# Shifting TensorE's operand buffers to one common place modulo 256 bytes in a two-block transformer kernel

## The chip, the cores and the metric

The kernel runs on 1 core of one Trainium2 chip. The metric is the device time of one execution in microseconds (us). TensorE is PE below (PEld is its loading of the stationary operand), VectorE is DVE, ScalarE is ACT, GpSimd is POOL and SyncE is SP. All arithmetic has float32 inputs and outputs, one batch of 256 tokens of width 1024.

## The reference, cut to what matters

Two blocks follow each other. The first has two layers of attention (three kinds beside each other) and a gated feed-forward part; the second has one layer of four recurrent or attention branches and a mixture of 16 experts.

```python
def hybrid_layer(x, c, ...):                       # two of these
    mod = jax.nn.silu(c) @ ada_w + ada_b
    h = rms_norm(x, norm_mix_g) * (1 + sc_m) + sh_m
    proj = h @ w_in                                # split into three attentions and their gates
    ...
    merged = (jax.nn.sigmoid(ga) * (o_na @ w_br_na) + jax.nn.sigmoid(gb) * (o_mla @ w_br_mla)
              + jax.nn.sigmoid(gc) * (o_gqa @ w_br_gqa))
    x = x + g_m * (merged @ w_out)
    h = rms_norm(x, norm_ffn_g) * (1 + sc_f) + sh_f
    gate, up = jnp.split(h @ ffn_w_gate_up, 2, axis=-1)
    x = x + g_f * ((jax.nn.silu(gate) * up) @ ffn_w_down)

def second_block(x, ...):
    h = mixer(x, w_in, ...)                        # rg-lru, gated delta rule, stick breaking, gla
    x = layer_norm(DN_ALPHA * x + h, ln1_g, ln1_b)
    h = moe(x, ...)                                # 16 experts, 2 per token
    x = layer_norm(DN_ALPHA * x + h, ln2_g, ln2_b)

def moe(x, ...):
    for e in range(N_EXPERTS):
        h = jax.nn.silu(x @ w_gate[e]) * (x @ w_up[e])
        y = y + combine[..., e:e + 1] * (h @ w_down[e])
```

## The kernel before

Every large product is made of rounded parts. A float32 operand is held as a pair: a high part rounded to the type `float32r`, and a low part that is the rest. A product of 128 rows is then three matmuls in `float32r`, high by high, high by low and low by high, which add into one PSUM bank. `products` (L443 to L460) writes these three in a loop over the chunks of 128 of the contraction, eight for a width of 1024, so 24 matmuls follow each other without a wait. The profile calls all of them L459.

The tokens' pairs are `hT_pair` (`hP` in the code, the normed tokens, turned), `merge_pair` (the attentions' outputs and the merged ones), `ffnh_aT` (the feed-forward part's hidden values), `mixer_pair`, `gathered_pair` and `hT_pair` again (the tokens gathered for experts 8 to 15 and 0 to 7), `expert_hidden_T` and `gather_table` (hidden values of even and of odd experts). The weights' pairs are the slots of a ring: `layer_split` in the first block, `split_w` in the mixer, `expert_split` in the experts. SP loads a unit of 1 MB into a raw slot (`layer_raw`, `raw_w`, `expert_raw`), ACT rounds it into the high half of a pair slot (L172), DVE subtracts into the low half (L184), and PE uses the pair and gives the slot free.

Each matmul has a stationary operand of 128 columns, which is loaded first, and a moving operand of 64 to 512 columns. In the profile's names the moving operand stands first: `bank<-layer_split,hT_pair ... 128x256` moves 256 columns of weights past 128 stationary columns of tokens (kind "tok" in `products`), and `bank<-hT_pair,split_w` moves tokens past stationary weights. Experts move 512 columns of weights (L2465 for gate and up, L2482 for down), the feed-forward part's down product too (L1894). The load of the next stationary operand (PEld) runs while the matmul before it streams.

The order on each engine is written out by hand. In the first block the projection's and the attention's steps are woven: matmuls of the next weight units fill the time in which a softmax is computed. In the feed-forward part and in the experts nothing is woven in but a few transposes. In the mixer a branch's recurrence runs on DVE and ACT while `products` of later units go on beside it (L349, `woven`).

Of the kernel before, what the change touches and what calls it, by code (L numbers as in the profile page):

```python
# [20 lines left out]
P = 128  # L21
# [70 lines left out]
def new_sem(nc, name):  # L92

    return nc.alloc_semaphore(name + LAYER[0])
# [131 lines left out]
def program(nc, A, OUT):  # L226
    es = ExitStack()
    with es:
        def sb(name, shape, stack=es, dtype=FP):
            return stack.enter_context(nc.sbuf_tensor(name + LAYER[0], shape, dtype))  # L230
# [10 lines left out]
        def const(name):  # L241
            at, n = layout[name]
            if at < first_width:
                return cst[:, at:at + n]
            return tables["second"][:, at - first_width:at - first_width + n]

        ident, ones = const("ident"), const("ones")
        x = sb("x", [P, TILES, D])
        hT = sb("hT", [P, KD, S])
        hP = sb("hT_pair", [P, 2, KD, S], dtype=FR)  # L250
        rstat = sb("rstat", [P, 8])
        half_neg = sb("half_neg", [P, 64])
        half_set = new_sem(nc, "half_set")
        strips_written = new_sem(nc, "na_strips_written")
        strips = nc.dram_tensor("na_bias_strips", [DEPTH, 64, 4, 7 * 64], FP, kind="Internal").ap()
# [343 lines left out]
        def split_fm(tag, src, pair, chunks):  # L599

            hi_done = new_sem(nc, f"{tag}_hi")
            n = chunks // 4
            with nc.Block() as block:
                @block.scalar
                def _(act):
                    for b in range(4):
                        nc.scalar.activation(pair[:, 0, n * b:n * b + n, :], src[:, n * b:n * b + n, :],
                                             ACT.Copy).then_inc(hi_done, 1)

                @block.vector  # L610
                def _(dve):
                    for b in range(4):
                        dve.wait_ge(hi_done, b + 1)
                        nc.vector.tensor_tensor(pair[:, 1, n * b:n * b + n, :], src[:, n * b:n * b + n, :],
                                                pair[:, 0, n * b:n * b + n, :].bitcast(FP),
                                                ALU.subtract)
# [111 lines left out]
        def hidden_index(first, blocks):  # L728

            def gu(n, up):  # L730
                return first + (up if n == 0 else 3 * n - 1 + up)

            def dn(n):
                return first + (3 * n + 4 if n < blocks - 1 else 3 * n + 2)

            return gu, dn
# [1311 lines left out]
        def second_part():  # L2048
# [69 lines left out]
            with ExitStack() as st:  # L2118
                raw_w, split_w = sb("expert_raw", [P, 5, UNIT], st), sb("expert_split", [P, 4, 2, UNIT], st, FR)
                ring = Ring(nc, "experts", raw_w, split_w, expert_units)  # L2120
                comb, rest = (sb(name, [P, TILES, N_EXPERTS], st) for name in ("combine", "combine_rest"))
                member = sb("group_member", [P, TILES, 4], st)
                most = sb("most_tokens", [P, 1], st)
                most_int = sb("most_tokens_int", [1, 1], st, mybir.dt.int32)
                key = sb("slot_key", [P, TILES, 4], st)
                final = FinalNorm(raw_w, len(expert_units))
                with ExitStack() as s1:
                    xP = sb("x3_pair", [P, 2, TILES, D], s1, FR)
                    G = sb("gather_table", [P, TILES, 4, P], s1, FR)
                    scratch = sb("silu_hidden", [P, D], s1)  # L2130
                    g_ready, combined = new_sem(nc, "route_tables_out"), Count(nc, "route_combined")
                    route = routing(ring, comb, member, key, rest, most, most_int, xP, G, s1, ln_rows, scratch, g_ready, combined)
                    routed_experts(ring, comb, xP, G, s1, scratch, route, g_ready, combined, final)
                n_most = nc.values_load(most_int[0:1, 0:1], min_val=0, max_val=S)

                with nc.If(n_most > P):
                    for engine in (nc.tensor, nc.vector, nc.scalar, nc.gpsimd, nc.sync):
                        engine.nop()
                    ring = Ring(nc, "dense", raw_w, split_w, dense_units)
                    split_fm("x3_split", hT, hP, KD)  # L2140
                    gated_hidden("dense", ring, hidden_index(0, n_hidden), n_hidden, lambda n, t: rest[:, t, n // per:n // per + 1])
                    scaled_add("rest", 1.0)
                    final.again(sb("rest_norm_junk", [P, D], st))
                nc.end_ifs()

        def scaled_add(tag, factor):
            step = Count(nc, f"{tag}_added")
            with nc.Block() as block:
                @block.vector  # L2150
                def _(dve):
                    for q in range(4):
                        t, cut = q // 2, slice((q % 2) * 512, (q % 2) * 512 + 512)
                        signal(nc.vector.scalar_tensor_tensor(x[:, t, cut], x[:, t, cut], factor, ps[4 + q][:, :],
                                                              ALU.mult, ALU.add), step)
# [126 lines left out]

        def routing(ring, comb, member, key, rest, most, most_int, xP, G, st, ln_rows, scratch, g_ready, combined):

# [55 lines left out]
            def vector(dve):  # L2340
# [42 lines left out]
                for t in range(TILES):  # L2383
                    for g in range(GROUPS):
                        ins = v.tensor_scalar(G[:, t, g, :], const("slot"), key[:, t, g:g + 1], None, ALU.is_equal)  # L2385
                ins.then_inc(g_ready, 1)
# [18 lines left out]

        def routed_experts(ring, comb, xP, G, st, scratch, route, g_ready, combined, final):

            v, a = nc.vector, nc.scalar
            N, GROUPS, PER = N_EXPERTS, 4, N_EXPERTS // 4  # L2410
            other = sb("gathered_pair", [P, 2, KD, S], st, FR)
            gathered = (hP, other)
            GT = sb("scatter_table", [P, GROUPS, S], st, FR)
            w_slot = sb("slot_weights", [P, N], st)
            silu, act_ = scratch[:, 0:512], scratch[:, 512:1024]
            aT_ = (sb("expert_hidden_T", [P, 2, 4, P], st, FR), G)
            oP = sb("expert_out", [P, 2, D], st, FR)

# [313 lines left out]
        def mixer(ring, s1, U_A, U_QKV, U_GGATE, U_MERGE, U_SB, U_GLA, U_LGATE, U_BR, U_OUT, load_rows):  # L2733
# [136 lines left out]
            with ExitStack() as s2:  # L2870
                m, part = arena(6 * D, TILES, D), arena(8 * D, 512)
                step = Count(nc, "mixer_step")
                yP_ = sb("mixer_pair", [P, 2, 2, 4, S], s2, FR)
                yP = [hP[:, :, 4 * n:4 * n + 4, :] for n in range(2)] + [yP_[:, n, :, :, :] for n in range(2)]
                split = LateSplit(ring, U_BR, yT[2:4], yP[2:4])
                jobs = []
                for n in range(4):
                    for nb in range(2):
                        for t in range(TILES):
                            def out(src, n=n, nb=nb, t=t):  # L2880
                                at = (n % 2) * D + nb * 512
                                gate = (gates_01, gates_23)[n // 2][:, t, at:at + 512]
                                dst = m[:, t, nb * 512:nb * 512 + 512]
                                if n == 0:
                                    return v.scalar_tensor_tensor(dst, gate, 1.0, src, ALU.add, ALU.mult)
                                done(v, v.scalar_tensor_tensor(part[:, :], gate, 1.0, src, ALU.add, ALU.mult), step)
                                return v.tensor_tensor(dst, dst, part[:, :], ALU.add)

                            jobs.append(Job(U_BR + 2 * n + nb, "tok", t, 512, False, out, k=4, lhs=yP[n],
                                            unit_width=512, wait=split.wait(n)))  # L2890
                project("mixer_merge", ring, jobs, norm=split)
                jobs = []
                for nb in range(4):
                    for t in range(TILES):
                        cut = slice(nb * 256, nb * 256 + 256)

                        def out(src, t=t, cut=cut):
                            return v.scalar_tensor_tensor(x[:, t, cut], x[:, t, cut], 2 * ALPHA, src, ALU.mult, ALU.add)

                        jobs.append(Job(U_OUT + nb, "tok", t, 256, False, out))  # L2900
                project("mixer_out", ring, jobs, banks=4, norm=OnlyTurn(ring, Turn("mixer_T", m, hP), U_OUT),
                        extra={"sync": load_rows})
# [764 lines left out]
```

## Time and profile before

| what | value |
|---|---|
| median of 3 runs | 1793.5 us (1790.39 to 1795.96) |
| the profiled execution's own time | 1795.87 us |
| its span | 1794.2 us |
| PE busy, share of the span | 1600.5 us, 89% |
| PEld busy | 1447.5 us, 81% |
| DVE busy | 1223.8 us, 68% |
| ACT busy | 819.3 us, 46% |
| mean share of TensorE's clock granted | 0.948 |
| HBM read | 345.29 MB, 194 GB/s over the span |

Busy time of PE counts each matmul from its start to its last result, and several are under way at once. So how fast matmuls follow each other is not seen in the busy time or in the mean length of one; it is seen in how many start in a stretch. Where a row of the timeline says that n matmuls took t us, the distance between two starts is (t less the length of the last one) divided by (n - 1); this text calls it the spacing.

### The profile page before, as it was taken

The numbers are of one execution on the slowest core, as the hardware profiler recorded it, in microseconds if no ns is written. First come the engines' busy times: TensorE is split into PE (matmuls) and PEld (weight loads), VectorE is DVE, ScalarE is ACT, GpSimd is POOL, SyncE is SP. The second block draws the span as 40 slices with busy tenths as digits, with TensorE's granted clock in tenths as the row PEclk, the third lists the DMA queues.
The fourth block names the chain that finished last, engine by engine and source line by source line (L and its number), as shares of the span: only waits on it lengthen the run. The fifth ranks groups of instructions, "written<-read, shape, count | busy, mean of one in ns | idle before, by whom it ended". The sixth has DMA issues, their size and how long they took to land. (4 is left out here: it accounts for less than half of the span.)

```text
span 1794.2 us, 25495 instructions
## 1 busy us (share of the span) xinstructions
PE 1600.5 (89%) x10701; PEld 1447.5 (81%) x10701; DVE 1223.8 (68%) x1352; ACT 819.3 (46%) x952; POOL 43.1 (2%) x60
## 2 busy tenths in 40 slices
PE   2799998999899999899969898886788969999995
PEld 2789887999798988899959897875687767888884
DVE  4887586988757558666544875534565768898895
ACT  1345543433334553433423563224443346777774
POOL 0100000000010000000000000000000000000000
PEclk9999999999999999999979999987787989999998
DMA  8975445999844325567346463111131537999992
GB/s 307 314 239 164 142 133 184 357 323 320 277 138 141 118 71 165 200 212 235 118 127 197 132 187 118 47 48 36 59 118 36 194 129 255 368 351 363 363 355 120
DMA packets 226056, 348.05 MB, mean 194 GB/s; under 512 B 14612, under 2 KB 156672, under 8 KB 225808
## 3 DMA queue, kind: packets, MB, share of 16 engines
q1 hardware_dynamic: 225936, 346.36, 57.7%
q8 instruction: 86, 1.41, 0.3%
q14 instruction: 34, 0.28, 0.0%
HBM read 345.29 MB, written 1.97 MB: 194 GB/s over the span
## 5 line engine op out<-in xcount | busy, mean ns | idle before, releaser
L459 PE MATMUL bank<-layer_split,hT_pair 128*128 128x256 f32 (+2 forms) x4032 | 514.4, 287 | 30.5 <-DVE hT_pair L1031 20.8
L459 PEld LDWEIGHTS bank<-layer_split,hT_pair 128*128 128x128 f32 x4032 | 487.8, 191 | 44.3 <-issue 28.8
L184 DVE TENSOR_TENSOR layer_split<-layer_raw,layer_split 128x2048 fp32r<-128x2048 f32 x122 | 279.6, 2292 | 97.7 <-ACT layer_split L172 96.1
L172 ACT ACTIVATE layer_split<-layer_raw 128x2048 fp32r<-128x2048 f32 x122 | 233.6, 1915 | 189.6 <-PE bank L459 76.8
L184 DVE TENSOR_TENSOR expert_split<-expert_raw,expert_split 128x2048 fp32r<-128x2048 f32 x96 | 219.3, 2289 | 30.4 <-ACT expert_split L172 30.2
L172 ACT ACTIVATE expert_split<-expert_raw 128x2048 fp32r<-128x2048 f32 x96 | 183.7, 1918 | 58.9 <-PE bank L2465 32.9
L459 PE MATMUL bank<-split_w,hT_pair 128*128 128x256 f32 (+1 forms) x1248 | 178.6, 307 | 15.4 <-PEq L2699 5.0
L459 PEld LDWEIGHTS bank<-split_w,hT_pair 128*128 128x128 f32 x1248 | 168.1, 206 | 26.6 <-issue 19.9
L184 DVE TENSOR_TENSOR split_w<-raw_w,split_w 128x2048 fp32r<-128x2048 f32 x52 | 119.2, 2292 | 65.5 <-ACT split_w L172 64.9
L1894 PE MATMUL bank<-layer_split,ffnh_aT 128*128 128x512 f32 x528 | 127.0, 396 | 2.8 <-DVE ffnh_aT L1962 2.8
L172 ACT ACTIVATE split_w<-raw_w 128x2048 fp32r<-128x2048 f32 x52 | 99.4, 1912 | 61.9 <-PE bank L459 51.7
L459 PE MATMUL bank<-hT_pair,split_w 128*128 128x256 f32 x960 | 120.2, 286 | 5.0 <-DVE hT_pair L315 4.4
L459 PEld LDWEIGHTS bank<-hT_pair,split_w 128*128 128x128 f32 x960 | 117.7, 193 | 6.8 <-issue 5.5
L1894 PEld LDWEIGHTS bank<-layer_split,ffnh_aT 128*128 128x128 f32 x528 | 98.0, 188 | 25.8 <-DVE ffnh_aT L1962 3.3
L2465 PE MATMUL bank<-expert_split,hT_pair 128*128 128x512 f32 x384 | 92.5, 397 | 0.9 <-DVE gathered_pair L2577 0.9
L2465 PE MATMUL bank<-expert_split,gathered_pair 128*128 128x512 f32 x384 | 90.9, 392 | 0.0
L2465 PEld LDWEIGHTS bank<-expert_split,hT_pair 128*128 128x128 f32 x384 | 71.5, 188 | 18.0 <-ACT gathered_pair L2575 1.3
L2465 PEld LDWEIGHTS bank<-expert_split,gathered_pair 128*128 128x128 f32 x384 | 71.5, 188 | 15.0
L204 DVE SCALAR_TENSOR_TENSOR ada_acc<-layer_raw,silu_c,ada_acc 128x1024 f32<-128x1024 f32 x40 | 51.7, 1293 | 1.4
L1929 ACT ACTIVATE ffnh_aT<-bank 128x512 fp32r<-128x512 f32 x22 | 13.1, 597 | 79.9 <-PE bank L1882 79.9
L459 PE MATMUL bank<-layer_split,merge_pair 128*128 128x256 f32 x384 | 47.8, 284 | 0.4 <-DVE merge_pair L1765 0.4
L459 PEld LDWEIGHTS bank<-layer_split,merge_pair 128*128 128x128 f32 x384 | 46.7, 192 | 1.0 <-DVE merge_pair L1765 0.8
(466 smaller groups left out, 1860.2 us busy)
## 6 DMA issues: line engine op xcount, KB each, us to landing
layer_raw<-in_ada_w SPq DMA_DIRECT2D x48, 1024.0 KB, 6.7
layer_raw<-in_ffn_w_gate_up SPq DMA_DIRECT2D x44, 1024.0 KB, 5.8
raw_w<-in_w_in SPq DMA_DIRECT2D x40, 1024.0 KB, 5.3
layer_raw<-in_w_in SPq DMA_DIRECT2D x38, 1024.0 KB, 6.1
expert_raw<-in_w_gate SPq DMA_DIRECT2D x32, 1024.0 KB, 7.3
expert_raw<-in_w_up SPq DMA_DIRECT2D x32, 1024.0 KB, 7.5
expert_raw<-in_w_down SPq DMA_DIRECT2D x32, 1024.0 KB, 7.2
layer_raw<-in_ffn_w_down SPq DMA_DIRECT2D x22, 1024.0 KB, 5.1
```

Source lines behind the costliest of these rows:

```text
L172: self.nc.scalar.activation(self.pair[:, j % self.pairs, 0, 0:self.size[n]], self.raw[:, n % self.depth, 0:self.size[n]], ACT.Copy).then_i ...
L184: self.nc.vector.tensor_tensor(self.pair[:, j % self.pairs, 1, 0:self.size[n]], self.raw[:, n % self.depth, 0:self.size[n]], self.pair[:, ...
L204: self.nc.vector.scalar_tensor_tensor(acc[:, :], second, self.scale[:, 2 * q + 1:2 * q + 2], acc[:, :], ALU.mult, ALU.add).then_inc(self.l ...
L459: ins = nc.tensor.matmul(out, lhs, rhs, start=first and c == chunks[0] and tp + wp == 0, stop=last and c == chunks[-1] and tp == 1)
L1894: ins = nc.tensor.matmul(ps[4 + 2 * t + nb][:, :], self.aT[:, tp, c, t * P:(t + 1) * P], w[:, c, nb * 512:(nb + 1) * 512], start=n == 0 an ...
L1929: nc.scalar.activation(self.aT[:, 0, :, :].rearrange(flat), ps[2][:, :], ACT.Copy).then_inc(self.hi_out, 1)
L2465: ins = nc.tensor.matmul(ps[bank][:, :], gathered[e // PER // 2][:, tp, 4 * i + c, slot_cut(e // PER)], ring.view(u + i, wp, 4, 512)[:, c, :],
```

## The change

No instruction is added, removed or moved: on every engine the order is as it was, and only line numbers are 1 to 5 higher. What changes is where buffers begin. Five fillers that nothing reads or writes are allocated ahead of some buffers, `slot_weights` is allocated behind `expert_hidden_T` instead of ahead of it, and the scratch at the start of SBUF is 1024 bytes instead of 16384, which makes the room.

```diff
@@ program
         hT = sb("hT", [P, KD, S])
+        sb("offset_hT_pair", [P, 48])
         hP = sb("hT_pair", [P, 2, KD, S], dtype=FR)
         rstat = sb("rstat", [P, 8])
         half_neg = sb("half_neg", [P, 64])
+        sb("offset_rings", [P, 16])
@@ second_part
                     xP = sb("x3_pair", [P, 2, TILES, D], s1, FR)
+                    sb("offset_gather_table", [P, 32], s1)
                     G = sb("gather_table", [P, TILES, 4, P], s1, FR)
+                    sb("offset_scratch", [P, 32], s1)
                     scratch = sb("silu_hidden", [P, D], s1)
@@ routed_experts
             GT = sb("scatter_table", [P, GROUPS, S], st, FR)
-            w_slot = sb("slot_weights", [P, N], st)
             silu, act_ = scratch[:, 0:512], scratch[:, 512:1024]
             aT_ = (sb("expert_hidden_T", [P, 2, 4, P], st, FR), G)
+            w_slot = sb("slot_weights", [P, N], st)
             oP = sb("expert_out", [P, 2, D], st, FR)
@@ mixer
                 step = Count(nc, "mixer_step")
+                sb("offset_mixer_pair", [P, 8], s2)
                 yP_ = sb("mixer_pair", [P, 2, 2, 4, S], s2, FR)
@@ kernel
-    nc = bacc.Bacc("TRN2", target_bir_lowering=False, num_devices=1)
+    nc = bacc.Bacc("TRN2", target_bir_lowering=False, num_devices=1, dynamic_dma_scratch_size=1024)
```

The first byte of each buffer in its partition, from the built programs, and its rest modulo 256. Every slice of a pair that a matmul reads begins a multiple of 256 bytes behind its buffer's start, so the rest shown is that of each operand.

```
buffer                before            after
layer_split           102720, rest  64   87616, rest  64
split_w                88896, rest  64   73792, rest  64
expert_split          105280, rest  64   90176, rest  64
hT_pair                35712, rest 128   20544, rest  64
gather_table          187584, rest 192  172608, rest  64
expert_hidden_T       216960, rest 128  202048, rest  64
mixer_pair            204320, rest  32  189248, rest  64
merge_pair            208448, rest  64  193344, rest  64
ffnh_aT               224832, rest  64  209728, rest  64
gathered_pair         196416, rest  64  181568, rest  64
scatter_table         212800, rest  64  197952, rest  64
x3_pair               171200, rest 192  156096, rest 192
expert_out            221056, rest 128  206208, rest 128
```

Apart from `hT_pair`, `gather_table`, `expert_hidden_T` and `mixer_pair` the rest modulo 256 changes only for `rstat`, `half_neg` and `slot_weights`, which are small. `hT`, `x`, the raw slots, the constants and all work buffers of the branches keep theirs.

## Rows read from the trace of the kernel before

**Rows 1.** The page, first part: engine, busy us, share of the span, instructions.

```profile
PE 1600.5 (89%) x10701; PEld 1447.5 (81%) x10701; DVE 1223.8 (68%) x1352; ACT 819.3 (46%) x952; POOL 43.1 (2%) x60
```

**Rows 2.** By stage: stretch, length, busy PE, PEld, DVE, ACT, POOL; clock, DMA share, GB/s.

```profile
290.00:470.00 180.00, 176.37 (x1296) 165.01 (x1295) 150.32 (x117) 69.10 (x52) 0.00 (x0) 0.99 0.93 322
560.00:690.00 130.00, 127.26 (x907) 114.38 (x905) 80.37 (x129) 67.60 (x130) 0.00 (x0) 1.00 0.34 111
740.00:890.00 150.00, 150.00 (x1095) 139.87 (x1094) 85.52 (x59) 58.80 (x45) 0.00 (x0) 1.00 0.60 199
950.00:1100.00 150.00, 143.17 (x1159) 137.64 (x1158) 99.39 (x135) 78.60 (x97) 0.00 (x0) 0.99 0.54 166
1100.00:1450.00 350.00, 289.92 (x1876) 259.88 (x1875) 194.82 (x253) 123.63 (x144) 0.00 (x0) 0.85 0.24 76
1500.00:1765.00 265.00, 265.00 (x1180) 215.66 (x1179) 235.47 (x141) 193.05 (x129) 0.00 (x0) 1.00 0.98 355
```

**Rows 3.** PE's groups by shape: count, busy us, mean ns, idle before.

```profile
L459 PE MATMUL bank<-layer_split,hT_pair 128*128 128x256 f32 x3744 | 456.0, 282 | 28.1 <-DVE hT_pair L1031 20.8 <-DVE layer_split L184 5.0 <-ACT branch_gates L1306 2.3
L459 PE MATMUL bank<-split_w,hT_pair 128*128 128x256 f32 x1152 | 153.2, 296 | 10.4 <-PEq L500 3.4 <-ACT mixer_arena L2770 3.2 <-ACT merge_gates L2780 1.6
L459 PE MATMUL bank<-hT_pair,split_w 128*128 128x256 f32 x960 | 120.2, 286 | 5.0 <-DVE hT_pair L315 4.4 <-DVE split_w L184 0.6
L2465 PE MATMUL bank<-expert_split,hT_pair 128*128 128x512 f32 x384 | 92.5, 397 | 0.9 <-DVE gathered_pair L2577 0.9
L459 PE MATMUL bank<-layer_split,merge_pair 128*128 128x256 f32 x384 | 47.8, 284 | 0.4 <-DVE merge_pair L1765 0.4
L459 PE MATMUL bank<-layer_split,hT_pair 128*128 128x512 f32 x192 | 47.5, 400 | 1.9 <-DVE hT_pair L1759 1.9
L2482 PE MATMUL bank<-expert_split,gather_table 128*128 128x512 f32 x192 | 45.9, 395 | 0.0
L459 PE MATMUL bank<-split_w,hT_pair 128*128 128x512 f32 x96 | 25.4, 430 | 5.0 <-PEq L2699 5.0
```

**Rows 4.** PEld's groups: merge_pair and the experts (whole span), then layer_split,hT_pair, 331 to 345.2 us.

```profile
L459 PEld LDWEIGHTS bank<-layer_split,merge_pair 128*128 128x128 f32 x384 | 46.7, 192 | 1.0 <-DVE merge_pair L1765 0.8
L2465 PEld LDWEIGHTS bank<-expert_split,gathered_pair 128*128 128x128 f32 x384 | 71.5, 188 | 15.0
...
L459 PEld LDWEIGHTS bank<-layer_split,hT_pair 128*128 128x128 f32 x96 | 11.0, 188 | 0.0
```

**Rows 5.** The timeline of PE, four runs of 256 columns: start us, length us, group, count.

```profile
266.07 8.08 PE L459 MATMUL bank<-layer_split,merge_pair 128*128 128x256 f32 x66
302.19 9.59 PE L459 MATMUL bank<-layer_split,hT_pair 128*128 128x256 f32 x80
755.83 7.42 PE L459 MATMUL bank<-layer_split,hT_pair 128*128 128x256 f32 x64
959.39 20.42 PE L459 MATMUL bank<-hT_pair,split_w 128*128 128x256 f32 x172
```

**Rows 6.** PE's groups by shape, 300 to 400 us, then 800 to 900 us.

```profile
L459 PE MATMUL bank<-layer_split,hT_pair 128*128 128x256 f32 x572 | 67.7, 280 | 0.0
L1894 PE MATMUL bank<-layer_split,ffnh_aT 128*128 128x512 f32 x120 | 29.1, 398 | 0.0
...
L459 PE MATMUL bank<-layer_split,hT_pair 128*128 128x256 f32 x576 | 66.9, 277 | 0.0
L1894 PE MATMUL bank<-layer_split,ffnh_aT 128*128 128x512 f32 x134 | 32.4, 396 | 0.0
```

**Rows 7.** The chain that ended last, in the experts: start us, length us, what, count.

```profile
1511.73 5.59 PE bank L2465 x24
1517.33 5.60 PE bank L2482 x24
...
1639.47 5.59 PE bank L2482 x24
1645.06 5.46 PE bank L2465 x24
1650.95 5.49 PE bank L2465 x24
```

**Rows 8.** The page's DMA queues and issues: queue, packets, MB, share; then one issue group.

```profile
q1 hardware_dynamic: 225936, 346.36, 57.7%
...
layer_raw<-in_ffn_w_gate_up SPq DMA_DIRECT2D x44, 1024.0 KB, 5.8
```

## The prediction, as it was put on record

> **What bounds the kernel now.** I read the page first: PE is busy for 89% of the span, and the next engine for 68% [rows 1]. Busy PE is not PE at its peak, so the windows by stage come second. From 290 to 470 us and from 740 to 890 us (feed-forward parts) PE is busy for 176.4 of 180 and 150 of 150 us, and in the experts, 1500 to 1765, for 265 of 265; the woven attention stretch from 560 to 690 has 127.3 of 130. DVE is well below that except in the experts, where it has 235.5 of 265 and the DMA engines a share of 0.98. Only the mixer's later part, 1100 to 1450, leaves PE idle for 60 of 350 us [rows 2]. So where PE is full, the time is the number of matmuls times their spacing, and a change of the spacing goes straight into the span. The third view is therefore the one that gives spacings: runs in the timeline, and the chain.
>
> **Four spacings in the trace.** For 256 moving columns the runs in [rows 5] give:
> - `layer_split` past `merge_pair`, both with rest 64: (8.08 - 0.28) / 65 = 120.0 ns.
> - `layer_split` past `hT_pair`, rests 64 and 128: (7.42 - 0.28) / 63 = 113.3 ns in one run, (9.59 - 0.28) / 79 = 117.8 ns in another. The same shape and the same two buffers hold either spacing for dozens of matmuls.
> - `hT_pair` past `split_w`, rests 128 and 64: (20.42 - 0.28) / 171 = 117.8 ns.
>
> The lengths used for the last matmul are the groups' means [rows 3]. For 512 columns the chain gives 5.60 us from start to start for 24, so 233.3 ns, with `hT_pair` and the hidden buffers (rests 128 and 192 against 64), and 5.46 to 5.49 us, so 227.5 to 228.8 ns, with `gathered_pair` (64 against 64), the clock being 1.00 in all of it [rows 2, 7].
>
> So the trace of before already holds operands at a common place, and they say two different things: 512 columns run 5 ns faster there, 256 columns run 2 to 7 ns slower. In the 120 ns runs every stationary load takes 192 ns, in the 113 ns runs 188, in the experts' 227 ns runs 188 [rows 4]. I read this as the load of the next stationary operand and the streaming of the moving one getting in each other's way once per matmul or not, by how their starts stand to each other. With 512 columns the load has slack to be late in; with 256 columns it has nearly none. That the buffers' region is not what counts follows from the same table of addresses: `expert_hidden_T` and `mixer_pair` lie as high in SBUF as `merge_pair` and `gathered_pair`.
>
> The Trainium skill, page "TensorE: Matmul & The Clock Gate", section "Step-by-step: what each phase is for", says that loading the next tile's weights takes no SBUF read bandwidth from the running matmul. By that the change would give exactly nothing; the 192 against 188 ns and the three spacings of one shape speak against it in this kernel.
>
> **The change, part by part.** All terms are counts times a difference of spacing, at the profiled execution's 1795.9 us (span 1794.2), which is 2.4 above the median of the runs.
>
> *A, 256 columns of `layer_split` past `hT_pair`, 3744 matmuls [rows 3].* What is their mean spacing now? From 800 to 900 us 576 of them, 134 of 512 columns and some 28 small ones fill 100 us: (100 - 134 x 0.2275 - 4.3) / 576 = 113.2 ns. From 300 to 400: (100 - 120 x 0.2275 - 6.6) / 572 = 115.5 ns [rows 6]. (4.3 and 6.6 us are my estimates for the small ones, at about 0.11 us each and 0.43 for four wide ones.) I take 114.5, so reaching the 120.0 of `merge_pair` costs 5.5 ns each, with 4.5 and 6.7 as ends. Of the 3744, 44 units of gate and up weights [rows 8] at 48 matmuls are 2112, in stretches where PE never idles: 2112 x 5.5 = 11.6 us, all on the path. The other 1632 are in the projections and attention: 9.0 us. There PE is at 97 to 98% busy, but a semaphore wait shorter than a matmul's length does not show as idle, and part of a slower filler is absorbed by it. I take four fifths, 7.2 us.
>
> *B, `split_w` past `hT_pair`, 1152 matmuls [rows 3].* Their mean of 296 ns instead of 282 has stretches at the lower level of the clock in it (0.85 is granted in the mean from 1100 to 1450 [rows 2]), and I count nothing for those. At the higher level I take about 1000, by 5.5 ns 5.5 us. Before 1100 nearly all counts, behind it PE waits for the recurrences anyway for 60 us. I take 3.6 us.
>
> *C, `hT_pair` past `split_w`, 960 matmuls [rows 3].* From 117.8 to 120.0: 2.1 us, most of it in the full stretch around 960 us. I take 1.9.
>
> *D, 512 columns.* 16 runs of 24 of L2465 with `hT_pair` and 16 of L2482 (192 with `gather_table` [rows 3], as many with `expert_hidden_T`) go from 5.60 to about 5.48 us: 32 x 0.12 = 3.8 us less. DMA is at 355 GB/s and a share of 0.98 there, so it could eat a part of this; the second eight experts already run at the shorter spacing without a wait in the chain [rows 7], so I let it stand. The first block's 192 [rows 3] give 1.0 us; 96 of `split_w` past `hT_pair` and as many past `mixer_pair` lie where PE is partly idle, 0.5 us. Together 5.3 us less.
>
> *E, nothing.* The smaller scratch: all of the large traffic is issued by SP on one queue [rows 8], so no descriptor is written there. `slot_weights` is read as one column by DVE. ACT and DVE work between raw and pair slots, both of which keep rest 64. `merge_pair`, `ffnh_aT` and `gathered_pair` keep theirs. If DVE or ACT were slower at the new places of `hT_pair`, they have 20% and more of slack except in the experts.
>
> Sum: 11.6 + 7.2 + 3.6 + 1.9 - 5.3 = **+19.0 us**, so 1814.9 for an execution like the profiled one and **1812.5 us** against the median. Ends: at 4.5 ns, with half of the woven ones absorbed and all of D at 6.5, 9.5 + 3.7 + 2.5 + 1.0 - 6.5 = +10.2 (1804); at 6.7 ns with little absorbed and D cut to 3, 25.1 + 6.6 + 2.1 - 3.0 = +30.8 (1824).
>
> **The rivals.**
> 1. *Partly so.* A run keeps its spacing, as the 113.3 and 117.8 ns runs of the same two buffers show, so a common place may have a better state too that `merge_pair`'s 16 runs of 24 happened not to enter. Half of A to C then gives 12.2 - 5.3 = +6.9: 1800. Against it: `merge_pair`'s loads are 192 ns in the mean of all 384 [rows 4], and the 66 matmuls of [rows 5] hold 120.0 throughout.
> 2. *Only 512 columns react.* `merge_pair` differs from `hT_pair` in one more thing: its high and low halves are 4096 bytes apart, not 8192. If that makes the 120 ns, A to C are nothing and D is left: 1793.5 - 5.3 = 1788. It decides where the new `hT_pair` runs in the feed-forward part stay at 113 to 118 ns.
> 3. *The other side: a common place locks every run into its best state.* 256 columns all at 113.3: 3744 x 1.2 + 1152 x 1.2 + 960 x 4.5 = 4.5 + 1.4 + 4.3 = 10.2, and D 5.3: 15.5 less, 1778. For it: 512 columns do just that, and the change makes all pairs alike. Against it: the one 256-column pair that has a common place has the worst spacing of all.
> 4. *Nothing.* The rest modulo 256 is not what matters, but some finer or coarser step in the addresses that the change keeps or moves at random: 1793.5. For it: the two spacings of one shape in [rows 5] come without any difference of place. Against it: 512 columns sort by place without an exception in the rows. The Trainium skill's page named above would give this 1793.5 too, as two read ports that never meet.
>
> **How the numbers follow.** My forecast holds 0.62; rival 1 0.12, rival 2 0.11, rival 3 0.08, rival 4 0.07. A measurement of this kernel tells about 0.3%, 5.4 us, from no change. Slower: 0.62 + 0.12 = 0.74. Rival 2 is at -0.3% itself and splits: same 0.07 + 0.05 = 0.12, faster 0.08 + 0.06 = 0.14. The forecast's own range is 1803 to 1823. To leave out no more than two tenths, the range reaches over rivals 1 and 4: 1790 to 1822.
>
> **What would show it.** The timeline of the feed-forward part: 64 matmuls of `layer_split` past `hT_pair` would take (63 x 120) + 283 ns = 7.84 us instead of 7.42, their stationary loads 192 ns instead of 188, and the stretches 290 to 470 and 740 to 890 (some 1000 and 860 such matmuls at the density of [rows 6]) would be about 4.5 and 6 us longer, the first less for its size because it is partly at 117.8 now. In the experts all runs of 24 would take 5.46 to 5.49 us, those of L2482 too. `merge_pair` and `ffnh_aT` would be unchanged. I am wrong in A if the new `hT_pair` runs are not at 120; wrong only in the absorbed share if they are and the total is off; wrong in D if the first eight experts keep 5.60.

## The result, and the profile after

The change made the kernel slower: 1813.86 us median (1806.97 to 1817.71, 5 runs) against 1795.96 (1790.39 to 1799.27, 5 runs), a ratio of 1.0098 with a 95% interval of 1.0079 to 1.0117, so 14 to 21 us. The forecast was 1812.5 with a range of 1790 to 1822; it was made from the first three runs of the kernel before, whose median was 1793.5. The profiled execution after took 1816.28 us with a span of 1814.6, 20.4 more than the span before, at a granted clock of 0.947 against 0.948.

First come PE's groups by shape in the kernel after (count, busy us, mean ns, idle before). They answer to [rows 3].

```profile
L461 PE MATMUL bank<-layer_split,hT_pair 128*128 128x256 f32 x3744 | 476.5, 288 | 26.7 <-DVE hT_pair L1033 21.2 <-DVE layer_split L184 3.7 <-ACT branch_gates L1308 1.7
L461 PE MATMUL bank<-split_w,hT_pair 128*128 128x256 f32 x1152 | 158.0, 301 | 9.2 <-ACT mixer_arena L2774 3.1 <-ACT mixer_arena L2784 1.8 <-DVE split_w L184 1.7
L1896 PE MATMUL bank<-layer_split,ffnh_aT 128*128 128x512 f32 x528 | 126.9, 396 | 2.8 <-DVE ffnh_aT L1964 2.8
L461 PE MATMUL bank<-hT_pair,split_w 128*128 128x256 f32 x960 | 121.7, 289 | 4.5 <-DVE hT_pair L317 4.4
...
L2469 PE MATMUL bank<-expert_split,hT_pair 128*128 128x512 f32 x384 | 90.4, 392 | 0.9 <-ACT gathered_pair L2579 0.9
L461 PE MATMUL bank<-layer_split,merge_pair 128*128 128x256 f32 x384 | 47.8, 284 | 0.5 <-DVE merge_pair L1767 0.5
L461 PE MATMUL bank<-layer_split,hT_pair 128*128 128x512 f32 x192 | 46.6, 396 | 1.9 <-DVE hT_pair L1761 1.9
L2486 PE MATMUL bank<-expert_split,expert_hidden_T 128*128 128x512 f32 x192 | 45.2, 390 | 0.0
L2486 PE MATMUL bank<-expert_split,gather_table 128*128 128x512 f32 x192 | 44.8, 389 | 0.0
```

Busy time counts overlapping matmuls of a group once, so with the counts equal its difference is close to the sum of the differences of spacing. 256 columns of `layer_split` past `hT_pair` took 456.0 us and take 476.5, which is 5.5 ns for each of 3744. `split_w` past `hT_pair` went from 153.2 to 158.0 and `hT_pair` past `split_w` from 120.2 to 121.7. The untouched `merge_pair` stays at 47.8, and `ffnh_aT` at 126.9 where it had 127.0. The 512-column groups fall: 92.5 to 90.4, 47.5 to 46.6 and 45.9 to 44.8. So one change lengthens one width and shortens the other.

Three runs of the timeline of PE after (start us, length us, group, count) give the spacings themselves, as [rows 5] did.

```profile
258.97 16.20 PE L461 MATMUL bank<-layer_split,merge_pair 128*128 128x256 f32 x133
769.75 8.44 PE L461 MATMUL bank<-layer_split,hT_pair 128*128 128x256 f32 x69
974.74 25.84 PE L461 MATMUL bank<-hT_pair,split_w 128*128 128x256 f32 x214
```

The second is (8.44 - 0.28) / 68 = 120.0 ns where it was 113.3 or 117.8, the third (25.84 - 0.29) / 213 = 120.0 where it was 117.8, and the first has 120.6 with a short wait in it. The loads of the stationary operand take as long as `merge_pair`'s did before [rows 4]. This is PEld's group from 767.6 to 777.5 us after.

```profile
L461 PEld LDWEIGHTS bank<-layer_split,hT_pair 128*128 128x128 f32 x84 | 10.1, 192 | 0.0
```

The chain that ended last, after (start us, length us, what, count), answers to [rows 7]. Every run of 24 is at 5.44 to 5.49 us now, those of the down product too.

```profile
1536.13 5.49 PE bank L2469 x24
1541.63 5.44 PE bank L2486 x24
1547.07 5.44 PE bank L2469 x24
...
1644.42 5.44 PE bank L2486 x24
```

Last, where it comes in. I cut both traces at the same instructions: the feed-forward part's first and last down product, and the experts' first and last product. The rows are stretch, length, busy PE, PEld, DVE, ACT and POOL with counts, then clock, DMA share and GB/s. The counts show that a row of the one kernel holds the same work as that of the other. Before:

```profile
0.00:311.60 311.60, 256.69 (x1880) 238.38 (x1881) 219.10 (x286) 127.55 (x211) 17.77 (x26) 0.99 0.64 211
311.60:484.60 173.00, 171.59 (x1225) 158.28 (x1224) 144.62 (x113) 68.23 (x51) 0.00 (x0) 1.00 0.93 322
484.60:747.05 262.45, 241.30 (x1828) 225.13 (x1828) 169.20 (x243) 122.72 (x205) 16.32 (x21) 0.98 0.45 140
747.05:912.90 165.85, 164.44 (x1173) 152.16 (x1172) 92.75 (x68) 61.20 (x46) 0.00 (x0) 1.00 0.52 172
912.90:1494.25 581.35, 484.78 (x3353) 445.07 (x3352) 346.05 (x487) 235.90 (x296) 6.71 (x9) 0.87 0.36 113
1494.25:1777.00 282.75, 281.33 (x1248) 228.45 (x1248) 245.12 (x148) 198.96 (x135) 0.00 (x0) 1.00 0.93 336
```

After:

```profile
0.00:316.70 316.70, 263.22 (x1880) 245.53 (x1881) 219.19 (x286) 127.61 (x212) 17.93 (x26) 0.98 0.64 209
316.70:495.10 178.40, 176.99 (x1225) 163.75 (x1224) 145.28 (x113) 67.79 (x51) 0.00 (x0) 1.00 0.90 309
495.10:761.70 266.60, 245.21 (x1829) 229.43 (x1829) 169.85 (x243) 122.61 (x205) 16.60 (x21) 0.98 0.45 138
761.70:933.00 171.30, 169.89 (x1173) 157.63 (x1172) 92.96 (x68) 61.04 (x46) 0.00 (x0) 1.00 0.51 166
933.00:1519.10 586.10, 489.21 (x3353) 450.72 (x3352) 345.87 (x487) 235.87 (x296) 6.71 (x9) 0.87 0.36 112
1519.10:1797.40 278.30, 276.88 (x1248) 228.24 (x1248) 244.91 (x148) 198.74 (x135) 0.00 (x0) 1.00 0.94 341
```

The two feed-forward rows are 5.4 and 5.45 us longer, the mixer 4.75, the experts 4.45 shorter. The two woven stretches ahead of the feed-forward rows are 5.1 and 4.15 us longer, which makes the rest of the 20.4. Of the 3744 matmuls with 256 columns, each feed-forward row holds 864 and each woven one 1008; the first gate and up units lie ahead of the first down product and so in the woven rows. The first woven row has one thing more in it: TensorE was granted the lower of its two clock levels (1.2 against 2.4 GHz) for 13.7 us there after the change and for 6.8 us before, so not all of its 5.1 us need be spacing. In the second it was 10.2 us both times. DVE's and ACT's busy times are the same within 0.7 us in every row, so the difference comes from PE.

### The profile page after: what moved, and what is told of

It reads as the page before. It is cut to its first block and busy times, and to the rows that moved or that the text cites. A ratio compares the mean times of both kernels' runs of the same rounds, so it can differ in the third digit from the quotient of the medians.

```text
span 1814.6 us, 25495 instructions
## 1 busy us (share of the span) xinstructions
PE 1621.8 (89%) x10701; PEld 1475.3 (81%) x10701; DVE 1225.0 (68%) x1352; ACT 818.4 (45%) x952; POOL 43.6 (2%) x60
## 5 line engine op out<-in xcount | busy, mean ns | idle before, releaser
L461 PE MATMUL bank<-layer_split,hT_pair 128*128 128x256 f32 (+2 forms) x4032 | 533.9, 293 | 28.6 <-DVE hT_pair L1033 21.2
L461 PEld LDWEIGHTS bank<-layer_split,hT_pair 128*128 128x128 f32 x4032 | 508.3, 195 | 41.6 <-issue 29.3
L172 ACT ACTIVATE layer_split<-layer_raw 128x2048 fp32r<-128x2048 f32 x122 | 233.2, 1911 | 188.9 <-PE bank L461 87.7
L461 PE MATMUL bank<-split_w,hT_pair 128*128 128x256 f32 (+1 forms) x1248 | 182.9, 310 | 14.3 <-PEq L2703 5.0
L461 PEld LDWEIGHTS bank<-split_w,hT_pair 128*128 128x128 f32 x1248 | 172.8, 208 | 24.8 <-issue 15.9
L1896 PE MATMUL bank<-layer_split,ffnh_aT 128*128 128x512 f32 x528 | 126.9, 396 | 2.8 <-DVE ffnh_aT L1964 2.8
L461 PE MATMUL bank<-hT_pair,split_w 128*128 128x256 f32 x960 | 121.7, 289 | 4.5 <-DVE hT_pair L317 4.4
L461 PEld LDWEIGHTS bank<-hT_pair,split_w 128*128 128x128 f32 x960 | 119.4, 197 | 6.0 <-issue 5.6
L2469 PE MATMUL bank<-expert_split,hT_pair 128*128 128x512 f32 x384 | 90.4, 392 | 0.9 <-ACT gathered_pair L2579 0.9
L461 PE MATMUL bank<-layer_split,merge_pair 128*128 128x256 f32 x384 | 47.8, 284 | 0.5 <-DVE merge_pair L1767 0.5
L1569 ACT ACTIVATE probT<-bank 128x512 f32<-128x512 f32 x32 | 19.2, 599 | 63.1 <-PE bank L1402 63.1
```

Of the source, the lines that this page charges most:

```text
L172: self.nc.scalar.activation(self.pair[:, j % self.pairs, 0, 0:self.size[n]], self.raw[:, n % self.depth, 0:self.size[n]], ACT.Copy).then_i ...
L461: ins = nc.tensor.matmul(out, lhs, rhs, start=first and c == chunks[0] and tp + wp == 0, stop=last and c == chunks[-1] and tp == 1)
L1569: a.activation(probT[:, n % 2, :, :].rearrange("p k s -> p (k s)"), ps[2 + n % 2][:, :], ACT.Copy).then_inc(copied, 1)
L1896: ins = nc.tensor.matmul(ps[4 + 2 * t + nb][:, :], self.aT[:, tp, c, t * P:(t + 1) * P], w[:, c, nb * 512:(nb + 1) * 512], start=n == 0 an ...
L2469: ins = nc.tensor.matmul(ps[bank][:, :], gathered[e // PER // 2][:, tp, 4 * i + c, slot_cut(e // PER)], ring.view(u + i, wp, 4, 512)[:, c, :],
```

## The experiments

The theory on which the prediction stood: the distance, modulo 256 bytes, between where the moving operand and the stationary one begin sets the spacing of matmuls, and a common place is the worst for 256 columns and the best for 512. All kernels are the kernel before, with its scratch cut to 1024 bytes to have room, and buffers moved by fillers; the ring slots keep rest 64 in all but the last. Ratios are against runs of the kernel before on the same chip. "Mean spacing" below is worked out from the trace: the mean distance between the starts of successive matmuls of one group, at the full granted clock, with those left out that waited (more than 1.3 times the group's median).

### Only the scratch

```diff
-    nc = bacc.Bacc("TRN2", target_bir_lowering=False, num_devices=1)
+    nc = bacc.Bacc("TRN2", target_bir_lowering=False, num_devices=1, dynamic_dma_scratch_size=1024)
```

> The kernel before with only the scratch at the start of SBUF cut to 1024 bytes, so every buffer moves down by 15360 bytes (60 times 256) and keeps its rest modulo 256. Theory (the rest modulo 256 of moving against stationary operand sets the spacing, and nothing else in the addresses does): no change, ratio 0.998 to 1.002, layer_split past hT_pair at 113.3 and 117.8 ns, experts at 5.60 us with hT_pair. Rival (a coarser step of the addresses matters, or the scratch itself): spacings differ from those of before, ratio off by 0.3% or more.

1797.06 us against 1796.31, ratio 0.9996 (0.9976 to 1.0017). Mean spacing 114.3 ns for `layer_split` past `hT_pair` (114.35 before), 233.3 in the experts with `hT_pair` (233.3), 119.9 for `merge_pair` (119.9). One number moved: 5 of 38 groups of 24 of `hT_pair` past `split_w` ran at 113 instead of 118 ns, and the mean fell from 117.8 to 117.2. So moving all by 60 times 256 bytes, and the scratch itself, cost nothing, and a pair of buffers can hold either of two spacings without any difference of place.

### Only hT_pair at the common place

```diff
+        sb("offset_hT_pair", [P, 48])
         hP = sb("hT_pair", [P, 2, KD, S], dtype=FR)
...
         half_neg = sb("half_neg", [P, 64])
+        sb("offset_rings", [P, 16])
```

> Of the change only the place of hT_pair (rest 64 instead of 128; ring slots, hidden buffers and mixer_pair keep the rests of before). Theory: terms A, B and C in full and of D only the experts' first 16 runs, the first block's 192 and split_w's 96: +24.3 - 3.2 = +21 us, ratio 1.010 to 1.014, that is some 2 to 3 us slower than the whole change; hT_pair's 256-column runs at 120.0 ns, L2482 still at 5.60 us for 24. Rival (the other moved buffers carry part of the loss): ratio under 1.008.

1819.4 us, ratio 1.0125 (1.0104 to 1.0145): inside what was expected. So moving `hT_pair` alone brings the whole loss. `hT_pair`'s 256-column groups are at 119.7 to 120.0 ns, and the down products of the experts stay at 233.3 and 232.7. The whole change brought those to 227.6 and 226.7, which is worth 2.2 us for 384 matmuls. The two ratios, 1.0125 and 1.0098, have intervals that overlap, so that gain is read from the spacings and not from the time.

### hT_pair at four other places

The same two fillers with other sizes: 64 and 192 bytes for rest 192, 128 and 128 for rest 0, 224 and 32 for rest 96, 32 and 224 for rest 160.

> hT_pair with rest 192, that is 128 bytes from the slots' rest of 64, all else as before. Theory (256 bytes is the period): a spacing of its own, not that of the common place: layer_split past hT_pair between 113 and 118 ns, ratio 0.99 to 1.005, experts with hT_pair near 5.6 us (gather_table with rest 192 has 232 ns now). Rival (the period is 128 bytes): the same as a common place, 120.0 ns and ratio near 1.012, experts with hT_pair at 5.46.

> hT_pair with rest 0, 64 bytes below the slots' rest, all else as before. Theory (what counts is by how much the stationary operand is ahead of the moving one): with layer_split moving, hT_pair now stands where the weights stood for hT_pair past split_w, so those runs at 117.8 ns, and hT_pair past split_w in turn at 113.3 to 117.8 ns: +3744 x 3.3 = +12 us, +1152 x 3.3 = +4, -2, ratio about 1.006. Rival (only an exact common place is bad, any other place is alike): 113 to 118 ns mixed as before, ratio 0.998 to 1.002.

> hT_pair 32 bytes above the slots' rest (96 against 64), all else as before. Theory with steps of 64 bytes: rest 96 lies in the same 64 bytes as 64 does, so runs near 120 ns and a ratio near 1.012. Rival (a continuous distance): between 113 and 120, a ratio near 1.005.

> hT_pair 96 bytes above the slots' rest (160 against 64), all else as before. Theory with steps of 64 bytes: like rest 128, mean spacing of layer_split past hT_pair about 114.4 ns, ratio 0.998 to 1.002. Rival (a continuous distance): between rest 128 (114.4) and rest 192 (118.7), so about 116.5 ns and a ratio near 1.005.

PE's group of 3744 in each (busy us and mean ns, against 456.0 and 282 before and 476.5 and 288 after), first with rest 192, then 0, 96 and 160:

```profile
L461 PE MATMUL bank<-layer_split,hT_pair 128*128 128x256 f32 x3744 | 474.3, 287 | 27.9 <-DVE hT_pair L1033 20.7 <-DVE layer_split L184 5.5 <-ACT branch_gates L1308 1.8
```

```profile
L461 PE MATMUL bank<-layer_split,hT_pair 128*128 128x256 f32 x3744 | 462.6, 283 | 27.6 <-DVE hT_pair L1033 20.8 <-DVE layer_split L184 4.8 <-ACT branch_gates L1308 2.0
```

```profile
L461 PE MATMUL bank<-layer_split,hT_pair 128*128 128x256 f32 x3744 | 469.4, 285 | 26.8 <-DVE hT_pair L1033 20.7 <-DVE layer_split L184 4.4 <-ACT branch_gates L1308 1.8
```

```profile
L461 PE MATMUL bank<-layer_split,hT_pair 128*128 128x256 f32 x3744 | 469.1, 285 | 27.7 <-DVE hT_pair L1033 20.9 <-DVE layer_split L184 5.0 <-ACT branch_gates L1308 1.8
```

All mean spacings in one table. The distance is where the stationary operand begins less where the moving one does, modulo 256. With `hT_pair` stationary it is its rest less 64, with `hT_pair` moving it is 64 less its rest, so each kernel gives two distances.

| distance, bytes | 256 columns, `hT_pair` stationary, ns | 256 columns, `hT_pair` moving (past `split_w`), ns | 512 columns, experts, `hT_pair` stationary, ns |
|---|---|---|---|
| 0 | 119.8 (change) | 119.9 (change) | 227.6 (change; median 227) |
| 32 | 118.3 (rest 96) | | 233.1 |
| 64 | 114.35 (before) | 113.7 (rest 0) | 233.3 |
| 96 | 118.0 (rest 160) | | 234.0 |
| 128 | 118.7 (rest 192) | 119.4 (rest 192) | 232.7 (median 232) |
| 160 | | 119.9 (rest 160) | |
| 192 | 116.5 (rest 0) | 117.8 (before) | 230.0 |
| 224 | | 116.9 (rest 96) | |

| rest of `hT_pair` | 64 | 96 | 128 (scratch alone) | 160 | 192 | 0 |
|---|---|---|---|---|---|---|
| ratio | 1.0125 | 1.0088 | 0.9996 | 1.0106 | 1.0095 | 1.0031 |
| interval | 1.0104 to 1.0145 | 1.0057 to 1.0119 | 0.9976 to 1.0017 | 1.0074 to 1.0138 | 1.0071 to 1.0119 | 1.0014 to 1.0048 |

What follows. First, the sign of the distance counts in the mean: 64 bytes one way gives 114, the other way 116.5 to 117.8, and `hT_pair` moved to the other side of the slots exchanges the two, as expected for rest 0. But both signs hold the same two spacings and differ in how often: before, 29 of 151 groups of 24 of `layer_split` past `hT_pair` ran at 118 ns, with rest 0 it was 107 of 151, and 43 held 113. (The ratio of 1.006 expected for rest 0 was about twice what came, for this reason in part.) Second, three of my expectations fell. For rest 192 I had at most 1.005 and it is 1.0095: half the period away is nearly as bad as the common place, which is what the rival of a period of 128 bytes said for 256 columns; but that rival also wanted the experts at 227 ns, and they stay at 232 in the median. For rest 160 I had 114.4 ns and it is 118.0, so steps of 64 bytes are not the grain; 32 bytes change it. For rest 96 I had about 120 ns and a ratio of 1.012, with a rival of about 1.005; 118.3 ns and 1.0088 lie between the two, and no group of 24 of `layer_split` past `hT_pair` held 113. A smooth distance is not it either, since both neighbours of 64 are 4 ns worse. Of the eight distances tried for 256 columns one, 64 bytes, is good. Of the six tried for 512 columns 0 is the best and 192 lies between it and the rest. Buffers at other addresses agree with the table before the change: `expert_hidden_T` at distance 64 has 233.2 ns, `gather_table` at 128 has 232.5, and `mixer_pair` at 224, a seventh distance, has 233.3. For 256 columns the weights' slots stood at rest 64 in every kernel, so that the distance counts there, and not the place of `hT_pair` alone, rests on the two roles of `hT_pair` and on `merge_pair` below.

### Only merge_pair, away from the common place

```diff
+                sb("offset_merge_pair", [P, 16], st)
                 self.pair = sb("merge_pair", [P, 2, 2, 4, S], st, FR)
+                sb("offset_ffnh_aT", [P, 48], st)
                 self.aT = sb("ffnh_aT", [P, 2, 2, S], st, FR)
```

> Of the kernel before only merge_pair is moved, from the slots' rest of 64 to 128, the rest that hT_pair has there; its high and low halves stay 4096 bytes apart. Theory (place modulo 256 alone makes the 120 ns): its runs fall from 120.0 to the 113.3 or 117.8 ns of hT_pair, its stationary loads from 192 to 188 or a mix, about 2 us less in all, too little for one look at the time. Rival (the distance of its halves or its stage makes the 120): 120.0 ns as before.

One execution, 1794.01 us, which is too few to tell a difference in time. The run in its timeline of PE, and its PEld group:

```profile
257.75 16.82 PE L459 MATMUL bank<-layer_split,merge_pair 128*128 128x256 f32 x147
```

```profile
L459 PEld LDWEIGHTS bank<-layer_split,merge_pair 128*128 128x128 f32 x384 | 44.4, 188 | 1.1 <-DVE merge_pair L1767 0.9
```

(16.82 - 0.28) / 146 = 113.3 ns where [rows 5] had 120.0, and the loads take 188 ns where they took 192. The distance between its halves is still 4096 bytes. So it is the place, in both directions: a pair brought to the common place goes from 113 or 118 to 120, and one taken from it goes from 120 to 113.

The same trace shows how far a group moves with no change of its distance. `hT_pair` past `split_w` was not touched, and its busy time is 118.2 us where it was 120.2:

```profile
L459 PE MATMUL bank<-hT_pair,split_w 128*128 128x256 f32 x960 | 118.2, 285 | 5.1 <-DVE hT_pair L315 4.5 <-DVE split_w L184 0.6
```

15 of its 38 groups of 24 ran at 113 ns, none before, and its mean spacing is 116.0 where it was 117.8. So a difference of less than 2 ns between two rows of the table says little about the distance. For the sign of the 64 bytes it is still enough: over all kernels the large groups have 113.6 to 115.4 ns at distance 64 and 116.0 to 117.8 at 192.

### Each width its own place

`merge_pair` as in the experiment before; the expert slots, `gathered_pair`, `gather_table` and `expert_hidden_T` all at rest 128, where `hT_pair` is; `mixer_pair` at 64 like `split_w`. The core of the edit:

```diff
+                sb("offset_experts", [P, 16], st)
                 raw_w, split_w = sb("expert_raw", [P, 5, UNIT], st), sb("expert_split", [P, 4, 2, UNIT], st, FR)
...
+                    sb("offset_gather_table", [P, 32], s1)
                     G = sb("gather_table", [P, TILES, 4, P], s1, FR)
+                    sb("offset_scratch", [P, 32], s1)
...
-            w_slot = sb("slot_weights", [P, N], st)
             silu, act_ = scratch[:, 0:512], scratch[:, 512:1024]
             aT_ = (sb("expert_hidden_T", [P, 2, 4, P], st, FR), G)
+            w_slot = sb("slot_weights", [P, N], st)
```

> Each width gets the place that the spacings favour. 256 moving columns: tokens 64 bytes above the weights (hT_pair as before, merge_pair moved to rest 128). 512 columns: a common place (expert slots, gathered_pair, gather_table and expert_hidden_T all at rest 128 like hT_pair, mixer_pair at 64 like split_w). Theory: -2.1 us for merge_pair's 384 at 5.5 ns, -3.8 us for 32 runs of 24 in the experts, -0.3 for mixer_pair: -6.2 us, ratio 0.9965 (0.994 to 0.998), and more than 20 us faster than the change. Rival (DMA at a share of 0.98 holds the experts): 0.999.

1788.81 us (1783.09 to 1797.87, 12 runs) against 1794.17, ratio 0.9969 (0.9951 to 0.9988), as expected. PE's groups (count, busy us, mean ns, idle before):

```profile
L2470 PE MATMUL bank<-expert_split,hT_pair 128*128 128x512 f32 x384 | 90.4, 392 | 0.9 <-DVE gathered_pair L2582 0.9
...
L459 PE MATMUL bank<-layer_split,merge_pair 128*128 128x256 f32 x384 | 45.6, 278 | 0.5 <-DVE merge_pair L1767 0.5
L2487 PE MATMUL bank<-expert_split,expert_hidden_T 128*128 128x512 f32 x192 | 45.2, 390 | 0.0
L2487 PE MATMUL bank<-expert_split,gather_table 128*128 128x512 f32 x192 | 44.8, 389 | 0.0
```

These are the experts' numbers of the change, with both operands at 128 instead of 64: for 512 columns the distance counts, not the place itself. This version is faster than the kernel before by its interval, and its median is 25 us below that of the change, though these two were not run side by side.

## Why the prediction was right

*The four spacings.* The reading that the trace of before already held the answer was right. The common place gave `hT_pair` the 120.0 ns of `merge_pair` at 256 columns, it gave the experts' products with `hT_pair` and the hidden buffers 5.44 to 5.49 us for 24 where `gathered_pair` had 5.46 to 5.49, and the reverse experiment took `merge_pair` back to 113.3.

*Term A.* It was 18.8 us, 11.6 for 2112 matmuls in the feed-forward parts and 7.2 for the other 1632. The rows of the trace are cut otherwise, so it is checked as a whole. The two feed-forward rows, with 1728 of the matmuls, grew by 10.85, which is 6.3 ns each: the mean spacing there went from 113.5 to 119.9, where the term had 5.5 ns for all. The two woven rows, with 2016, grew by 9.25; with 0.9 of gain of 192 wide matmuls added and 0.4 of loss of 192 with `hT_pair` moving taken off, that is 9.75. Term A so measures 20.6 us, and it was 1.8 too small. The step that missed is the absorbed fifth. In the second woven row, whose time at the lower clock was the same before and after, the spacings ask for 4.6 us (1008 matmuls from 114.9 to 119.8, and the two corrections) and 4.15 came: a tenth was absorbed. In the first they ask for 4.1 and 5.1 came; the longer time at the lower clock stands beside it, and what it cost is not shown. The busy time of the whole group grew by 20.5 us, which is 3744 at 5.5 ns.

One reading of the trace before was wrong. The prediction took the first feed-forward part to be partly at 117.8 ns already and gave it less for its size, from 115.5 ns between 300 and 400 us. The mean spacing in the two feed-forward rows was the same before, 113.5 in both, and they grew alike. In the first 12 us of that window the granted clock was 0.92:

```profile
300.00:312.00 12.00, 12.00 (x94) 11.96 (x94) 4.30 (x4) 0.63 (x2) 0.00 (x0) 0.92 0.90 265
```

*Terms B and C.* They were 5.5 us, less 0.5 of D, so 5.0 in the mixer; it took 4.75. The group of C grew by 1.5 us of busy time, not 2.1.

*Term D.* The experts were given 3.8 us and gave 4.45, the 4.4 of their spacings (384 matmuls by 5.7 ns, 192 by 5.6 and 192 by 5.8), so the doubt about the DMA did not come true; its rate rose from 336 to 341 GB/s there. The first block's 192 gave 0.9 for 1.0.

*Term E.* Nothing, as the scratch alone showed.

The sum was +19.0 for an execution like the profiled one, which grew by 20.4, and the median grew by 17.9. The misses partly offset each other, 1.8 us too little loss in A and 0.4 left out (the 192 with `hT_pair` moving in the first block) against 0.7 too little gain in D and 0.25 too much loss in the mixer, which is luck. From the median of 1795.96 instead of 1793.5 the same sum gives 1815.0. All misses are smaller than the interval of the result.

*The rivals.* Partly so: refused. Of 152 groups of 24 of `layer_split` past `hT_pair` at the full clock all have a median of 120 ns and means from 119.1 to 120.0; a better state did not turn up. Only 512 columns react: refused by the runs at 120.0, and by `merge_pair`, whose halves stayed 4096 bytes apart. A best state for all: refused for 256 columns, true for 512. Nothing: refused by the time and by the spacings.

The Trainium skill, page "SBUF — State Buffer", section "Who interferes with whom", has TensorE never waiting on anyone, with one read port for the moving operand and one for the stationary load. Two streams of TensorE itself are what this case moves against each other, and by six places of one buffer the time of the same instructions goes from ratio 0.9996 to 1.0125. No run here shows in which part of the path they meet. The prediction read the stationary load as one side of it, by its 192 ns, and the traces bear this out only in part. With 256 columns every group at the common place has loads of 191 to 192.5 ns in the mean at the full clock, and `merge_pair`'s fell to 188 with its spacing. But the 117.8 ns of `hT_pair` past `split_w` before the change, and its 119.9 with rest 160, come with loads of 188 ns, and in the experts with `hT_pair` the loads take 188 ns at 233 and at 227.6 alike. So 192 ns marks the common place at 256 columns and is no measure of the loss elsewhere. The reading that one load is late with 256 columns and has slack with 512 was not tested.

What stays open: by what mechanism the distance sets the spacing, why 64 bytes ahead is the good place for 256 columns and 0 for 512, and what puts a run into 113.3 or 117.8 ns at one distance.

## What to carry to other kernels

Look at the spacing of matmuls, not at their length or at busy time, and compare groups of one shape that differ in their buffers: the trace before a change often holds the changed case already. A rule of placement found on one width need not hold for another; here three quarters of the large matmuls had 256 columns and most of them paid 5.5 ns, for 5 to 6 ns won on most of the wide ones. Where a kernel is bound by TensorE, moving one buffer by 64 bytes is an edit worth a scan over its places, since no instruction changes with it.

## What the runs showed of the hardware that was not expected

- The same matmuls on the same data have mean spacings from 114.35 to 119.8 ns (256 columns of float32r, `layer_split` past `hT_pair`) by the distance of their operands in SBUF, and from 227.6 to 234.0 (512 columns, experts with `hT_pair`).
- At one distance the spacing has two steady values, 113.3 and 117.8 ns, which hold for dozens of matmuls. In the kernel with only its scratch changed, groups that had always been at 117.8 ran at 113.3 in 5 of 38, and in the one with only `merge_pair` moved in 15 of 38.
- Executions of one kernel differ by up to 1% (1786.8 to 1805.7 us for the scratch alone, at mean granted clocks from 0.953 to 0.944). With four to twelve runs of a kernel the 95% intervals of the ratio reach 0.17 to 0.32% to either side, so half a percent is about the smallest change that these runs tell.
